# Sums of squares of the second mixer's queries behind the first two heads' scores

### Which function is being tuned?

```python
qb = (rmsnorm(cqlat, g_qlat) @ w_uq).reshape(nb, t, B_HEADS, B_NOPE + B_ROPE)
qn = rmsnorm(qb[..., :B_NOPE], g_qn)
qr = rope(rmsnorm(qb[..., B_NOPE:], g_qr), pos)
...
oa = attn_a(q, qi, wi, cq)
ob = attn_b(qn, qr, cq)
return jnp.concatenate([oa, ob], axis=-1) @ w_out, new_rows
```

### Which lines change?

TensorE's sums are moved into the attention, behind the scores of its second head (`s == 1`). VectorE copies the 16 rows out of bank 4 after it has normalised the first head, and the first head's transposes wait for that copy. ScalarE's square root now works in place in SBUF, at step 8, behind the two small activations of `softplus_input()`, which stood behind the attention.

```diff
+        qb_taken = sem("qb_taken")
...
@@ ScalarE, attend @@
+                    if g0 == 0 and s == 8:
+                        softplus_input()
+                        act.wait_ge(qb_taken, 1)
+                        act.activation(sdq[0:16], sdq[0:16], ACT.Sqrt, bias=gcol("eps", rows=slice(0, 16))
+                                       ).then_inc(qb_sd, 1)
...
-            act.wait_ge(qb_ms, 1)
-            act.activation(sdq[0:16], PS[0:16, 4, 0:T], ACT.Sqrt, bias=gcol("eps", rows=slice(0, 16))
-                           ).then_inc(qb_sd, 1)
             attend(0, 0, 0)
-            softplus_input()
...
@@ VectorE, attend @@
                         e.then_inc(pn_ready, 1)
+                    if g0 == 0 and s == 1:
+                        dve.wait_ge(qb_ms, 1)
+                        dve.tensor_copy(sdq[0:16], PS[0:16, 4, 0:T]).then_inc(qb_taken, 1)
...
@@ TensorE, attend @@
                         mm.then_inc(sc_psum, 1)
+                    if g0 == 0 and s == 1:
+                        query_sums()
                     if 2 <= s < 10:
                         g = g0 + s - 2
                         pe.wait_ge(pn_ready, g + 1)
                         if g == 0:
-                            pe.wait_ge(qb_sd, 1)
+                            pe.wait_ge(qb_taken, 1)
...
-            pe.wait_ge(qkv_evac, 3)
-            ... (the sums, the same instructions)
+            def query_sums():
+                ...
             pe.wait_ge(qa_turned, 2)
```

More of the change, by code:

```diff
@@ L1520, in _ @@
                     ab_side(7)(2 * c + k)
-            pe.wait_ge(qkv_evac, 3)
[L1523 to L1530, removed]
+            def query_sums():
+                pe.wait_ge(qkv_evac, 3)
+                pe.wait_ge(qb_sq, 2)
+                for j in range(8):
+                    pe.matmul(PS[0:16, 4, 0:T], sel("sel128", j, 16), sqq[:, j, :], start=j == 0, stop=False)
+                pe.wait_ge(qb_sq, 3)
+                for j in range(4):
+                    c = GAIN["selpair"] + 14 - (8 + 2 * j)
+                    mm = pe.matmul(PS[0:16, 4, 0:T], gains[:, c:c + 16], sqq[:, 8 + j, :], start=False, stop=j == 3)
+                mm.then_inc(qb_ms, 1)
             pe.wait_ge(qa_turned, 2)
```

### What does the profiler show before the change?

One profiled execution on the slowest core, in us unless ns is written; L12 is line 12 of the kernel. 1 busy time (PEld: TensorE's weight loads), 2 busy tenths in 40 slices (PEclk: granted clock), 3 DMA queues, 4 the chain that ended last, 5 costly groups with the idle time before them and its releaser, 6 DMA issues.

```text
span 2908.0 us, 45168 instructions
## 1 busy us (share of the span) xinstructions
PE 2885.5 (99%) x18756; PEld 2827.2 (97%) x18756; DVE 1431.8 (49%) x1518; ACT 1069.1 (37%) x1231; POOL 178.9 (6%) x103
## 2 busy tenths in 40 slices
PE   9999899999999999999999999999999999999999
PEld 9997689999999999999999999899999999999999
DVE  7677553644443344334375774446443443443443
ACT  5333432433233233233244642434333333333332
POOL 0000001200000000000130251112000000000000
PEclk9999999999999999999999999999999999999999
DMA  6433004444444444444444444344444444444443
GB/s 229 135 106 116 23 30 145 139 144 142 141 142 143 143 144 139 145 140 143 145 145 153 146 157 144 117 145 145 152 152 148 150 152 148 150 152 150 148 152 132
DMA packets 112351, 405.32 MB, mean 139 GB/s; under 512 B 12608, under 2 KB 14192, under 8 KB 112048
## 3 DMA queue, kind: packets, MB, share of 16 engines
q1 hardware_dynamic: 108864, 392.64, 40.8%
q0 software_dynamic: 1616, 6.31, 0.6%
q10 hardware_dynamic: 1696, 3.73, 0.3%
HBM read 396.54 MB, written 6.09 MB: 138 GB/s over the span
## 4 chain that ended last, share of the span: by engine, by line
PE 97%; DVE 2%; ACT 1%; issue 0%; DMA 0%; ACTq 0%; DVEq 0%
PE PS L1308 30%; PE PS L1310 30%; PE PS L1309 30%; PE PS L1398 1%; PE PS L1434 1%; PE PS L1613 0%; PE PS L1614 0%; PE PS L1384 0%; ACT pr L453 0%; PE PS L1590 0%; DVE pr L858 0%; PE PS L1381 0%; PE PS L1742 0%; PE PS L1365 0%; DVE w_lo L788 0%
## 5 line engine op out<-in xcount | busy, mean ns | idle before, releaser
L788 DVE TENSOR_TENSOR w_lo<-stage,w_hi 128x1024 fp32r<-128x1024 f32 x740 | 927.0, 1255 | 1202.6 <-ACT w_hi L405 1202.2
L405 ACT ACTIVATE w_hi<-stage 128x1024 fp32r<-128x1024 f32 x740 | 783.5, 1059 | 1643.2 <-PE PS L1310 1638.5
L1308 PE MATMUL PS<-xh,w_hi 128*128 128x336 f32 (+1 forms) x3264 | 1027.1, 315 | 1.0 <-DVE kk L1009 0.6
L1310 PE MATMUL PS<-xh,w_lo 128*128 128x336 f32 (+1 forms) x3264 | 1021.9, 313 | 0.0
L1309 PE MATMUL PS<-xl,w_hi 128*128 128x336 f32 (+1 forms) x3264 | 1020.3, 313 | 0.0
L1308 PE MATMUL PS<-hh,w_hi 128*128 128x336 f32 (+1 forms) x2048 | 640.6, 313 | 0.0
L1310 PE MATMUL PS<-hh,w_lo 128*128 128x336 f32 (+1 forms) x2048 | 640.0, 312 | 0.0
L1309 PE MATMUL PS<-hl,w_hi 128*128 128x336 f32 (+1 forms) x2048 | 639.1, 312 | 0.0
L1308 PEld LDWEIGHTS PS<-xh,w_hi 128*128 128x128 f32 x3264 | 612.9, 188 | 4.6 <-issue 1.6
L1309 PEld LDWEIGHTS PS<-xl,w_hi 128*128 128x128 f32 x3264 | 615.4, 189 | 1.1
L1310 PEld LDWEIGHTS PS<-xh,w_lo 128*128 128x128 f32 x3264 | 612.7, 188 | 0.0
(11 more groups left out here) (310 smaller groups left out, 1516.3 us busy)
## 6 DMA issues: line engine op xcount, KB each, us to landing
stage<-in_wstream SPq DMA_DIRECT2D x740, 512.0 KB, 3.3
out_y<-x ACTq DMA_DIRECT2D x4, 672.0 KB, 3.4
out_s<-so POOLq DMA_DIRECT2D x8, 256.0 KB, 2.6
x<-in_x_in SPq DMA_DIRECT2D x6, 336.0 KB, 7.1
dmask<-in_ret POOLq DMA_DIRECT2D x4, 352.0 KB, 4.7
stage<-in_wstream SPq DMA_DIRECT2D x4, 256.0 KB, 3.8
s<-in_s_in POOLq DMA_DIRECT2D x1, 1024.0 KB, 5.1
x<-in_x_in SPq DMA_DIRECT2D x4, 168.0 KB, 4.0
```

The lines of the kernel that those rows point to most:

```text
L405: act.activation(w_hi[:, s, :], stage[:, s, :], ACT.Copy).then_inc(hi_ready, 1)
L788: dve.tensor_tensor(w_lo[:, s, :], stage[:, s, :], w_hi[:, s, :].bitcast(F32), ALU.subtract).then_inc(lo_ready, 1)
L1308: pe.matmul(out, wh, rh, start=first, stop=False)
L1310: mm = pe.matmul(out, wl, rh, start=False, stop=last)
```

### How long did it take before?

| | us |
|---|---|
| median of three runs | 2916.06 (2915.59 to 2917.22) |
| the profiled execution's own time | 2909.76 |
| its span in the profile | 2908.0 |
| TensorE busy | 2885.5 (99%) |
| VectorE busy | 1431.8 (49%) |
| ScalarE busy | 1069.1 (37%) |

### Did it help?

The kernel needs nearly the same time, 0.16% less.

| | before | after |
|---|---|---|
| median of 16 runs each, us | 2912.82 (2911.09 to 2917.22) | 2909.22 (2906.17 to 2915.95) |
| profiled execution's own time, us | 2909.76 | 2906.38 |
| its span, us | 2908.0 | 2904.6 |

The ratio of after to before is 0.9984, with a 95% interval of 0.9978 to 0.9991. That is 2.6 to 6.4 us faster; the medians differ by 3.6 us. Before's three runs that the prediction started from, with a median of 2916.06 us, are among the 16 and are three of the six highest. The profiled executions are single ones: the one of before lies 5.8 us under the lowest of these three runs.

A forecast was written before the change was run, and what follows sets the result against it. Outside the first attention the kernel was taken as bound by TensorE streaming weights (2885.5 us busy of 2908.0). With nothing given back, 2916.06 - 3.0 = 2913.0 us, range 2909.5 to 2917.0.

The forecast's parts named there:

- VectorE's copy: First attention: copying the 16 rows, an estimated 0.5 us, fits beneath the third head's scores, 1.4 us.
- about 3.0 us gained: First attention: VectorE takes the third head's scores at 289.6 us instead of 292.57.
- 1.65 us of idle time: After the last query projection, from about 278.4 us: TensorE's wait for VectorE to empty the banks, part of the gain.
- some filling of the loop: First attention's loop of TensorE, VectorE and ScalarE: the gain's other part beside the idle 1.65 us, given no size.
- the tail: First attention's end: ScalarE's added square root and 1.28 us table load, and the 2.23 us reciprocal, stay hidden; nothing given back.
- the rest of the kernel: Outside the first attention: TensorE streams weights, so what is won or lost shows at the end undiminished.
- The clock as the way to the other side: 328 to 370 us: low clock lengthened some 12 us loses 6 us, 3 net, giving 2919 us; slower by over 0.2%: 0.04.
- the first term of the sum: Whole kernel before the change: starting time 2916.06 us, from which the 3.0 us gain is subtracted.

### Why was the prediction right in its mechanism and missed in its time?

**Main cause of the measured outcome.** TensorE takes its matmuls in program order, and the sums of squares stood in front of scores that didn't depend on them. They cost twice there: TensorE waited 1.65 us for VectorE's bank copy, and VectorE and ScalarE then had nothing of the attention to do for the 6.9 us of the sums. With the scores of two heads in front, the third head reaches VectorE 3.27 us earlier, and the kernel's median went from 2912.82 to 2909.22 us. With TensorE's order alone changed, and ScalarE taking the square root out of the bank, the third head came 3.24 us earlier and the kernel took 2909.62 us. With the sums left in front and only VectorE's copy and the later square root put in, it came 0.12 us earlier and the kernel took 2914.47 us, which the runs don't tell from before. The Trainium skill, page "PSUM — Partial Sum Buffer", section "Engine vs sequencer instructions", states that matmuls start and complete in program order; the traces agree, since scores that were ready at 278.2 us ran at 286.94 before and at 278.22 after.

**The step "about 3.0 us gained" was right and slightly low.** The prediction put scores, sums and the third head's scores one behind the other, which gave 289.6 us for the third head on VectorE; it was 289.30. The sums made way for the third head's scores at 287.73 instead of about 288.2 us. Of this half microsecond, 0.18 us is that the scores could start at 278.22 instead of 278.4, and 0.18 us that a modelled duration of 2.81 us was added for them, while the sums followed them after 2.63 us. The last 0.1 us is the prediction's own addition: 278.4, 2.8 and 6.9 make 288.1. The gain in the traces of before and after is 3.2 to 3.4 us from there to the end, and the interval of the runs, 2.6 to 6.4 us, holds it and the forecast 3.0 us.

**The split of the gain was named, not sized.** The prediction spoke of 1.65 us of idle time "and some filling of the loop". Sums that ran early into another bank, still ahead of all scores, brought the third head to VectorE 1.72 us earlier. The other 1.5 us is VectorE's and ScalarE's work on the first two heads beneath the sums. About 1.0 us of it is that VectorE took the third head's scores 1.57 us after their start instead of 2.58. The other half microsecond is TensorE's: these scores started 2.26 us earlier, 0.54 us more than the 1.72, and 0.25 us of that is a wait for the first head's maxima that was gone. With the sums behind the first head's scores instead of the second's, 1.43 us were gained.

**VectorE's copy, the tail and the rest of the kernel were right.** The prediction hid VectorE's new copy of the 16 rows beneath the third head's scores, hid ScalarE's later square root at the attention's tail, and let the gain pass undiminished to the end. The copy took 0.50 us, as estimated, beneath those scores. ScalarE's table load (1.28 us) and square root (0.57 us) at step 8 ended 4.6 us before TensorE started on the products that use the copy behind them. The load wasn't gained but moved: the kernel before had it at 350.60 us, and both have 22 loads. The gain was 3.24 us at the last output product of the first attention and 3.4 us at the kernel's last output bank. For a change of tables the Trainium skill, page "ScalarE: Activation LUTs", section "What ACT_TABLE_LOAD costs", gives about 1.28 us for the load and 1.38 us for a drain. The trace agrees with the first and not with the second: the activation before ended at 315.99, the load ran from 316.01 to 317.29 and the square root started at 317.30, so the change cost 1.3 us.

**The clock as the way to the other side didn't come.** The prediction saw its strongest way to a slower kernel in a longer fall of TensorE's clock behind the first attention. The clock was granted 0.86 between 328 and 370 us before and 0.83 after, and the scores of the second attention were 3.21 us earlier all the same. That is one execution of each kernel. With the sums early in another bank, the one profiled execution lost 1.6 of its 1.72 us inside the attention, where the clock was 0.63 for 4 us that ran at 1.00 before, so one such fall can take away a gain of this size.

**What failed is the first term of the sum, 2916.06 us.** The prediction took the median of three runs as the level of the kernel before and subtracted the gain from it. The time was forecast as 2913.0 us with 2909.5 to 2917.0 as the range, and was 2909.22. The kernel before, whose three runs lay between 2915.59 and 2917.22 us, has a median of 2912.82 over 16 runs and 2913.07 over 33 others: the starting level was 3.2 us too high, as much as the whole gain. From 2912.82 the same sum, 3.0 us less, gives 2909.8. A warning was at hand: the profiled execution of before, from which the 3.0 us were worked out, had taken 2909.76 us, 5.8 us less than the lowest of the three. The 33 runs aren't spread evenly: 14 lie between 2912.3 and 2913.1 and 15 between 2915.4 and 2917.5 us. Their mean granted clock goes with it: 0.995 in all 14 of the first group, 0.993 or 0.994 in all 15 of the second, and 0.996 in the three runs below 2912 us. The range was laid around three runs of the upper group.

### What carries over to other kernels?

Where a small reduction with its own chain of waits stands between two stages, look whether independent work of the next stage can go in front of it on the in-order engine: it then fills the wait ahead of the reduction, and feeds the other engines during it. How much goes in front matters as much as that something does: one head's scores brought 1.4 us here and left VectorE idle for 6.2 us behind the first head, while two brought 3.2 us: the second head's maxima and the first head's normalisation were then done before the sums ended. A forecast to a few parts in ten thousand needs the spread of the runs before, not only of three that happen to agree. Two traces are best compared from a mark just ahead of the change: here they differed by up to 3.3 us before it.

### What did the runs show of the hardware?

TensorE's clock fell for a few microseconds in some executions and not in others, in code that is the same in all of them and ahead of the change. Between 235 and 245 us it was 1.00 in the traces of before and after, and 0.83 in all four experiments. Here of the kernel after, and then of the one with the sums behind the first head (windows, columns as above):

```profile
235.00:245.00 10.00, 10.00 (x57) 8.74 (x57) 6.17 (x5) 2.12 (x2) 0.00 (x0) 1.00 0.38 127
```

```profile
235.00:245.00 10.00, 10.00 (x48) 8.74 (x47) 5.50 (x5) 1.31 (x2) 0.00 (x0) 0.83 0.39 133
```

TensorE is busy throughout, but 48 matmuls fit where 57 did. Near the start of both windows stand the same eight matmuls of 8 rows, in the same two kernels:

```profile
236.44 2.52 PE L1405 MATMUL PS<-sdr,cst 8*128 8x336 f32 x8
```

```profile
236.70 2.52 PE L1405 MATMUL PS<-sdr,cst 8*128 8x336 f32 x8
```

ScalarE's split of the weights behind it starts at 246.65 and 248.43 us; with the 0.26 us by which the second trace was late already, the fall cost 1.5 us. The 0.83 is a mean of two levels: in the second trace the clock is 1.00 (2.4 GHz) up to 238 us, 0.50 (1.2 GHz) from 240 to 242 us and 1.00 again from 244 us. Each of the four experiments' traces has two such falls ahead of the bank copy, and each fall comes behind a group of six or eight matmuls of 8 rows, of which every trace has three (near 61, 237 and 270 us). But the same groups stand in the traces of before and after without any fall, and no run took them away, so the place suggests a connection and doesn't show it. A second such fall, 0.90 to 0.91 between 265 and 275 us, in three experiments makes up most of the rest of the 3.2 us by which they reach the bank copy later; the fourth (TensorE's order alone) has its other one between 60 and 70 us. The two groups of run times are about 3 us apart, the size of two such falls, and the mean clock of each run goes with its group. That it is these very falls isn't shown, since runs without a profile don't tell where their clock fell.
